# Weighted values of an attention unit placed directly in front of the next unit's seven transposes, and the fold of sums placed behind the second low part of probabilities

## What was changed

The weighted values of unit n-1 leave place 1 and are issued where unit n's first seven transposes stand, in front of them. On VectorE, the fold moves from behind the scores' minimum of unit n+1 to behind the low parts of the first two pieces of unit n, and behind the weight block's low part where that stands at this point.

```diff
                     at = {0: (2, 5), 7: (5, 7)}.get(n, (3, 6))
-                    between = {at[0]: lambda: p_transposes((0, 1)), at[1]: lambda: p_transposes((2,))}
-                    if n:
-                        between[1] = lambda: weighted_values(n - 1)
+                    def values_and_transposes():
+                        if n:
+                            weighted_values(n - 1)
+                        p_transposes((0, 1))
+
+                    between = {at[0]: values_and_transposes, at[1]: lambda: p_transposes((2,))}
@@
                     if n < 7:
                         ttr(n + 1)
-                    if n in (2, 4, 6):
-                        out_fold(n // 2 - 1)
                     if n == 0:
                         value_low(g, 0)
                         value_low(g, 1)
@@
                     if n not in (1, 2, 5, 6):
                         lo(u0 + 4 + n)
+                    if n in (2, 4, 6):
+                        out_fold(n // 2 - 1)
                     if n == 2 and g < G - 1:
                         key_consts(g + 1)
```

## What the kernel has to compute

```python
p_s = masked_softmax(s_s - slopes * d_s, d_s >= 0)
o_s = jnp.einsum('bgrqk,bgqkd->bgrqd', p_s.astype(v_g.dtype), v_g)
...
p_w = masked_softmax(s_w - slopes * d_w, vis_w)
o_w = jnp.einsum('bgrqk,bgkd->bgrqd', p_w.astype(v_w.dtype), v_w)
return gb[..., 0:1] * o_c + gb[..., 1:2] * o_s + gb[..., 2:3] * o_w
```

## Where the time went without the edit

| what | value |
|---|---|
| time, median of 3 runs | 1227.88 us (1227.8 to 1228.37) |
| profiled execution: time / span | 1228.12 us / 1226.4 us |
| TensorE (PE) busy | 1214.8 us, 99% of the span |
| VectorE (DVE) / ScalarE (ACT) busy | 834.7 us, 68% / 648.3 us, 53% |
| TensorE's granted clock | 9 tenths or more in all 40 slices |
| share of TensorE in the chain that ended last | 95% |
| longest waits of TensorE with a named releaser | 4.3, 1.3 and 1.2 us, none in the attention units |
| the seven transposes of group 1's unit 3 | first starts at 289.31 us, next matmul at 289.99 us |

### One profiled run, no edit

How to read it: one execution, slowest core, us unless ns; L and a number is a source line. 1 busy time by engine, 2 the same in 40 slices (tenths; PEclk the granted TensorE clock), 3 DMA queues, 4 the chain that set the end, 5 groups by cost and what they waited for, 6 DMA issues and landing times.

```text
span 1226.4 us, 16285 instructions
## 1 busy us (share of the span) xinstructions
PE 1214.8 (99%) x6005; PEld 1011.0 (82%) x6005; DVE 834.7 (68%) x1558; ACT 648.3 (53%) x1204; POOL 88.5 (7%) x78
## 2 busy tenths in 40 slices
PE   7999999999999999999999999999999999999998
PEld 6998887888878887888778888888888888888887
DVE  4526898899889888989673633434788788884321
ACT  6615788669776988677866532323423333232210
POOL 1000001400051002400120000000000000000000
PEclk9999999999999999999999999999999999999999
DMA  8612221133212321133218433334233333324340
GB/s 243 164 31 73 70 78 53 42 92 82 60 44 69 94 66 49 52 87 95 61 35 294 136 103 103 103 126 132 69 103 87 103 92 97 103 91 134 102 137 36
DMA packets 194179, 116.25 MB, mean 95 GB/s; under 512 B 51277, under 2 KB 175797, under 8 KB 194101
## 3 DMA queue, kind: packets, MB, share of 16 engines
q1 hardware_dynamic: 192199, 112.01, 32.0%
q10 hardware_dynamic: 1902, 3.21, 0.7%
HBM read 106.80 MB, written 8.39 MB: 94 GB/s over the span
## 4 chain that ended last, share of the span: by engine, by line
PE 95%; DVE 2%; ACT 1%; DMA 1%; issue 0%; ACTq 0%; SPq 0%; DVEq 0%
PE g L660 16%; PE g L662 16%; PE g L661 16%; PE t L653 5%; PE g L723 4%; PE g L725 4%; PE g L724 4%; PE ob L876 3%; PE s L860 3%; PE s L1030 2%; PE s L1028 2%; PE s L1029 2%; PE t L782 1%; PE s L944 1%; PE g L1029 1%; PE t L1030 1%
## 5 line engine op out<-in xcount | busy, mean ns | idle before, releaser
L1101 ACT ACTIVATE w_high<-wraw 128x1024 fp32r<-128x1024 f32 x175 | 184.3, 1059 | 278.1 <-DMA wraw<-in_ffn_w_up 138.4
L1662 DVE TENSOR_TENSOR w_low<-wraw,w_high 128x1024 fp32r<-128x1024 f32 x174 | 216.7, 1248 | 123.5 <-ACT w_high L1101 120.9
L660 PE MATMUL g<-hT_hi,w_high 128*128 128x512 f32 x360 | 157.6, 438 | 1.2 <-DVE hT_lo L1668 1.2
L662 PE MATMUL g<-hT_hi,w_low 128*128 128x512 f32 x360 | 141.1, 392 | 0.0
L661 PE MATMUL g<-hT_lo,w_high 128*128 128x512 f32 x360 | 140.8, 391 | 0.0
L660 PE MATMUL g<-h2T_hi,w_high 128*128 128x512 f32 x352 | 137.4, 390 | 0.3 <-DVE w_low L1662 0.2
L661 PE MATMUL g<-h2T_lo,w_high 128*128 128x512 f32 x352 | 137.0, 389 | 0.0
L662 PE MATMUL g<-h2T_hi,w_low 128*128 128x512 f32 x352 | 136.9, 389 | 0.0
L723 PE MATMUL g<-w_high,hT_hi 128*128 128x512 f32 x224 | 95.1, 424 | 0.0
L725 PE MATMUL g<-w_high,hT_lo 128*128 128x512 f32 x224 | 88.2, 394 | 0.0
L724 PE MATMUL g<-w_low,hT_hi 128*128 128x512 f32 x224 | 87.8, 392 | 0.0
(11 more groups left out here) (361 smaller groups left out, 2516.4 us busy)
## 6 DMA issues: line engine op xcount, KB each, us to landing
wraw<-in_w_in SPq DMA_DIRECT2D x140, 256.0 KB, 3.1
wraw<-in_ffn_w_up SPq DMA_DIRECT2D x88, 256.0 KB, 3.3
wraw<-in_ffn_w_down SPq DMA_DIRECT2D x44, 256.0 KB, 3.0
wraw<-in_w_proj_b SPq DMA_DIRECT2D x32, 256.0 KB, 3.2
yT_lo<-spill SPq DMA_DIRECT2D x6, 1024.0 KB, 9.9
wraw<-in_w_proj_a SPq DMA_DIRECT2D x16, 256.0 KB, 3.2
wraw<-in_w_out SPq DMA_DIRECT2D x16, 256.0 KB, 3.3
wraw<-in_w_in SPq DMA_DIRECT2D x24, 128.0 KB, 3.0
```

The source lines that it names most:

```text
L660: nc.tensor.matmul(gb[par][:, :], w, hi, start=k == 0, stop=False)
L662: return nc.tensor.matmul(gb[par][:, :], wl, hi, start=False, stop=last)
L1101: nc.scalar.activation(whi[slot_of(u)][:, :, :], wraw[u % 2][:, :, :], ACT.Copy).then_inc(w_hi, 1)
L1662: V.tensor_tensor(wlo[slot_of(u)][:, :, :], wraw[u % 2][:, :, :], whi[slot_of(u)][:, :, :].bitcast(F32), ALU.subtract).then_inc(w_lo, 1)
```

## Forecast, written ahead of the run

TensorE, busy 99% of the span, was taken to bound the kernel. With 0.8 to 1.6 us won at 16 seams and banks coming free as before, 1226.8 us was predicted, between 1224.6 and 1229.4 us.

## On the chip

The kernel needs nearly the same time, 0.27% more.

The kernel after the change took 1231.38 us (median of 10 runs, 1230.7 to 1232.12) against 1228.13 us before (10 runs): the ratio is 1.0027, with a 95% interval of 1.0017 to 1.0036. It is slower by 3.25 us. The profiled execution of after took 1231.23 us with a span of 1229.4 us, 3.0 us more than the span before.

The account below looks back on a forecast made before the run.

Parts of the forecast that it names:

- its pace at the seams: TensorE between small products and the projection: a return behind short matmuls costs about 0.10 us, and one such return falls away.
- new waits: Units 2, 4 and 6: ScalarE's copy gets its data only about 0.7 us before the transposes are done; banks expected free as before.
- no wait of TensorE lies in the attention units: Premise on the kernel before the change: TensorE is busy 99% of the span, at full clock, without waits in these units.
- The gain at the seams: Four units in each of four groups, 16 seams: 0.05 to 0.10 us won at each, 0.8 to 1.6 us in all.
- the high parts of unit 4 would start near 300.0 instead of 299.34 us: ScalarE: the later copy of half the sum (0.61 us) and the head's bias (about 0.7 us) delay the high parts.
- gives about as much back: VectorE: the fold, 0.70 us, no longer stands ahead of the low parts, about offsetting the later high parts; banks free as before.
- The other side that was named: Transposes of units 2 to 5 wait some 0.3 us each in four groups, about 1231.5 us; slower by over 0.2%: chance 0.15.

## Afterwards

### Why the prediction was wrong

An attention unit is counted here from the first score matmul at its head, and groups from 0. The main cause of the 3.25 us: with the weighted values directly in front of the transposes, ScalarE's copy of half the sum in units 2 and 4 gets its data too late (in unit 4 of group 1 it idles 0.96 us ahead of it). The copy stands in ScalarE's program ahead of the high parts, the copies of the transposed probabilities out of PSUM, so these come 0.80 us later in unit 4. VectorE, which makes the low parts from them and so frees the PSUM bank for the next transposes, then has nothing to do for 1.02 us, because the fold (its addition of the other half of the sum), which used to fill this time, has been moved behind it. It ends unit 4 1.0 us late and gives the bank back 1.00 us late in unit 5, where TensorE's three transposes can absorb about 0.53 us. They wait for the rest: 9.72 us for that unit instead of 9.18, 2.15 us over the four groups. Both parts are needed for that: with the weighted values moved and the fold put back, unit 5 took 9.135 us and the kernel 1228.5 us; with the fold moved alone the kernel took 1228.03 us, against 1227.82 us before on the same chip. The rest, 1.0 us, is in units 2, 3 and 4, 0.06 to 0.10 us each. By the units of the timeline it belongs to the late weighted values alone, since it stayed with the fold put back and went when they were put one k-tile earlier. The times of these two kernels, 1228.5 and 1228.46 us, do not tell them apart; what lies behind the last unit differs by up to 1.6 us between their profiles.

Point by point:

- That TensorE bounds the kernel, and that only its pace at the seams and new waits can move the time, held. TensorE's clock and instruction count did not move, and the loss is found unit by unit on its timeline. The premise that no wait of TensorE lies in the attention units did not hold to the end: the view of waits counts idle time from modelled ends and passes over short waits. Before the change the seven transposes of unit 3 in group 3 already started 0.05 us behind VectorE's last scaling of their probabilities, and 0.44 instead of 0.23 us behind the matmul in front of them.
- The gain at the seams, where TensorE goes from the short matmuls of the weighted values back to the projection, was put at 0.05 to 0.10 us at 16 places and was over-sized. The longer first projection matmul behind them (0.28 instead of 0.23 us) is saved, but the seven transposes take 0.71 instead of 0.68 us. Unit 1 came out 0.015 us shorter, and unit 5, with the fold put back, 0.05 us. That is about 0.25 us over four groups from these two units, not 0.8 to 1.6 us in all. In unit 1 part of the gain is lost again: its three transposes start 0.15 us behind the end of VectorE's first low part before and after, the distance at which they wait in unit 5. In unit 3 the wait for the probabilities takes all of it.
- That the high parts of unit 4 would start near 300.0 instead of 299.34 us, held up by the later copy, was right in kind and nearly in size: 0.80 us later in the unit where 0.66 us had been worked out.
- The step that failed is that the fold, which no longer stands ahead of the low parts on VectorE, "gives about as much back", so that the banks come free as before. For the first low parts of unit 4 it was nearly true: they came 0.25 us later in the unit (6.90 instead of 6.65 us behind its head). But the fold's 0.70 us were not gone. Before the change VectorE did the fold while it would have waited anyway; after it, VectorE waited 1.02 us, and then had the fold to do as well, in a unit in which it was busy 9.20 of 9.40 us before. With 0.2 us to spare in the unit, the postponed instruction came back as delay in the next one: the bank of unit 5 came free 1.00 us later behind its head, and not as before.
- The other side that was named, transposes of units 2 to 5 waiting 0.3 us each and about 1231.5 us, is what happened in kind, with two thirds of it in unit 5 instead of spread evenly; it was given a chance of 0.15. That its total came so near is luck in part: it added 4.8 us of waits and took off 1.2 us of gain, where units 2 to 5 lost 3.1 us and hardly any gain was left. The trace held the warning: in groups 1 to 3 VectorE had no more than about 0.4 us free in unit 3 and 0.2 us in unit 4, and in unit 3 the last scaling of the probabilities ended 0.05 to 0.17 us ahead of the transposes.

ScalarE's part rests on the order of its program. The Trainium skill, on the page "TensorE: Matmul & The Clock Gate", section "Architectural detail: the array is 16× 32×32, not 1× 128×128", says that ScalarE and VectorE work their queues off strictly first in, first out. The trace agrees: the seven transposes began at 299.27 us, and still the high parts stood behind the waiting copy and the bias until 300.71 us. Moving the copy behind the first two high parts brought VectorE's gap from 1.02 to 0.23 us.

In units 2 and 4 the small loss is the bank coming late, as in unit 5: in unit 4 of group 1 the three transposes started 0.30 us behind the projection matmul in front of them and took 0.27 us, before 0.24 and 0.24 us, and in both units of all four groups they started 0.15 us behind the end of VectorE's first low part, as in unit 5. The step out of the weighted values (0.29 us behind a 512-column matmul) and the seven transposes (0.68 us) were as before. In unit 3 the seven transposes waited for the scaled probabilities: in all four groups they started 0.06 us behind the end of VectorE's last scaling, though the view of waits names only one of these cases. Why the scaling itself came 0.09 us later in unit 3 of group 1 (its reciprocal starts 3.31 instead of 3.22 us behind the head) is not followed further; that stayed with the fold put back.

### What to carry to other kernels

When a product is moved later on the busiest engine, follow its first reader on the other engines: if that reader stands ahead of something urgent in its queue, the whole queue moves. A small instruction that fills another engine's unavoidable wait is free where it is and can cost its full length once it is moved behind the wait; the bill can come one stage later, so count an engine's free time over the next stage too. Lateness costs only what the next stage cannot absorb: here the 0.32 us that the moved fold alone makes VectorE late cost nothing, and the 1.00 us of the whole change cost about 0.5 us in unit 5. Two moves that each cost little or nothing alone (1.0 us for the weighted values and 0.0 us for the fold here, by the timeline) can cost 3.2 us together, so take such changes apart before judging them. A view of waits that counts from modelled ends passes over short waits; a constant distance from the end of the producer to the start of the reader shows them.

### What the runs showed of the hardware

A 128-column transposition in front of which another short matmul runs is no cheaper to reach than the projection: from a 128-column matmul to the next start it took 0.11 us both to a 512-column matmul and to a transposition, as from one transposition to the next, where the last two 128-column matmuls of the weighted values followed each other in 0.06 us. The seven transposes took 0.68 us behind a 512-column matmul and 0.71 us behind a 128-column one. Where they had waited for data they took 0.74 us behind either: in unit 3 after, and before the change in unit 1 of group 3, behind a 512-column matmul.
